# A half pass moved to the end of a mixture-of-experts kernel, with the residual carried into PSUM by identity products

**Trace summary.** The page is one execution under the profiler, slowest core; times in us unless marked ns, Lnnn a source line. Parts: engine busy times, 40 slices in busy tenths (PEclk is TensorE's granted clock), DMA queues, the critical chain, the costliest instruction groups (busy, mean ns, idle before and its releaser), DMA issues.

```text
span 1234.8 us, 16060 instructions
## 1 busy us (share of the span) xinstructions
PE 1181.4 (96%) x6446; PEld 676.2 (55%) x6447; DVE 396.6 (32%) x651; ACT 225.7 (18%) x388; POOL 80.9 (7%) x242
## 2 busy tenths in 40 slices
PE   7999999999999999899999999999999998999986
PEld 6999999985435354344434343535435353543532
DVE  4648586755233423021212111121212111221123
ACT  4533672133101010000101010101101010110111
POOL 4100000010201001101100010101011010100000
PEclk9999999999999999899999999999999999999998
DMA  6543226588999999999999999999999999999993
GB/s 228 155 165 109 100 86 246 189 311 320 426 428 426 429 426 427 425 425 428 426 429 426 428 423 421 404 403 424 428 427 428 427 427 427 428 427 428 426 424 143
DMA packets 51854, 443.69 MB, mean 359 GB/s; under 512 B 4956, under 2 KB 5052, under 8 KB 23040
## 3 DMA queue, kind: packets, MB, share of 16 engines
q1 hardware_dynamic: 50512, 439.43, 86.1%
q0 software_dynamic: 1264, 3.20, 1.0%
HBM read 440.63 MB, written 1.98 MB: 358 GB/s over the span
## 4 chain that ended last, share of the span: by engine, by line
PE 78%; DMA 17%; DVE 2%; issue 2%; SPq 1%; ACT 0%; POOLq 0%; POOL 0%; DVEq 0%; ACTq 0%
PE ps L1581 26%; PE ps L1635 18%; DMA wexp<-in_w_gate_up_dram 14%; PE ps L1498 7%; PE ps L1249 7%; PE ps L1250 7%; PE ps L1251 7%; DMA wexp<-in_w_down_dram 2%; PE ps L1514 1%; PE ps L1515 1%; PE ps L1548 1%; PE ps L1596 1%; PE ps L1349 1%; DMA raw<-in_w_in_dram 1%; PE ps L1506 1%
## 5 line engine op out<-in xcount | busy, mean ns | idle before, releaser
L1581 PE MATMUL ps<-wexp,xt 128*64 128x512 f32 (+1 forms) x2368 | 474.6, 601 | 23.3 <-DMA wexp<-in_w_gate_up_dram 17.9
L1581 PEld LDWEIGHTS ps<-wexp,xt 128*64 128x64 f32 (+1 forms) x2368 | 152.8, 132 | 315.8 <-issue 315.4
L1635 PE MATMUL ps<-wexp,act_t 128*64 128x512 f32 (+1 forms) x1184 | 232.5, 597 | 7.0 <-issue 3.2
L1635 PEld LDWEIGHTS ps<-wexp,act_t 128*64 128x64 f32 (+1 forms) x1184 | 87.8, 132 | 138.5 <-issue 138.4
L1163 DVE TENSOR_TENSOR y<-y,ps 128x1024 f32<-128x1024 f32 x51 | 60.8, 1219 | 219.6 <-PE ps L1515 217.6
L753 ACT ACTIVATE g<-g 128x512 f32<-128x512 f32 x33 | 20.8, 630 | 553.5 <-DVE g L1177 553.5
L1249 PE MATMUL ps<-act_h,split 128*128 128x384 f32 x352 | 117.9, 335 | 0.0
L1251 PE MATMUL ps<-act_h,split 128*128 128x384 f32 x352 | 117.6, 334 | 0.0
L1250 PE MATMUL ps<-act_l,split 128*128 128x384 f32 x352 | 117.6, 334 | 0.0
L1498 PEld LDWEIGHTS ps<-pick,xn 128*128 128x128 f32 x768 | 91.1, 196 | 14.8 <-issue 14.8
L1498 PE MATMUL ps<-pick,xn 128*128 128x128 f32 x768 | 94.1, 283 | 1.8 <-POOL pick L533 1.8
(11 more groups left out here) (303 smaller groups left out, 810.9 us busy)
## 6 DMA issues: line engine op xcount, KB each, us to landing
wexp<-in_w_gate_up_dram SPq DMA_DIRECT2D x106, 2048.0 KB, 21.9
wexp<-in_w_down_dram SPq DMA_DIRECT2D x52, 2048.0 KB, 23.0
wexp<-in_w_gate_up_dram SPq DMA_DIRECT2D x44, 1024.0 KB, 18.3
wexp<-in_w_down_dram SPq DMA_DIRECT2D x22, 1024.0 KB, 8.2
raw<-in_w_in_dram SPq DMA_DIRECT2D x20, 1024.0 KB, 5.1
raw<-in_w_proj_a_dram SPq DMA_DIRECT2D x4, 1024.0 KB, 5.7
raw<-in_w_out_dram SPq DMA_DIRECT2D x4, 1024.0 KB, 5.0
raw<-in_w_proj_b_dram SPq DMA_DIRECT2D x2, 1024.0 KB, 6.8
```

The lines of the kernel that those rows point to most:

```text
L1581: i_ = pe.matmul(ps[s0:s0 + w, b, :], xt[:, k, s0:s0 + w], wexp[place(k, x) % RINGS][:, at_:at_ + UC], start=k == 0, stop=k == CB - 1)
L1635: i_ = pe.matmul(ps[s0:s0 + w, 6 + c, :], act_, wexp[place(CB + m, x) % RINGS][:, D * kk + UC * c:D * kk + UC * c + UC], start=k == 0, sto ...
```

**Starting point.**

- median time: 1236.97 us
- time of the profiled execution: 1236.51 us
- its span: 1234.8 us
- TensorE busy: 1181.4 us, 96% of the span
- VectorE, ScalarE, GpSimd busy: 396.6, 225.7, 80.9 us
- read from HBM: 440.63 MB
- rate in most slices of the expert part: 424 to 429 GB/s
- rate from 1194 to 1200 us: 427 GB/s
- matmuls of gate-up / of down, share of the chain that ended last: 26% / 18%

**Task.**

```python
x = x + mix
x = x + moe(rms_norm(x, norm2_g))       # top 4 of 32; for one expert:
    gu = hb @ w_gate_up[e] + b_gate_up[e]          # 1024 -> 2048
    gate, up = gu[:, :1024], gu[:, 1024:]
    gate = minimum(gate, 7.0); up = clip(up, -7.0, 7.0)
    act = (up + 1.0) * (gate * sigmoid(1.702 * gate))
    out = act @ w_down[e] + b_down[e]              # 1024 -> 1024
    y[token] += out * gate_of(token, e)
y = x * rsqrt(mean(x * x) + 1e-6) * final_norm_g
```

**Change tried.** The half pass becomes the last unit, and the pair before it is loaded in units of 1 MB. The rows of `y` enter the six combine banks by products with the identity matrix ahead of the combine, which then adds to them; the six additions on VectorE are gone. Squares are summed by ScalarE from the banks for two token tiles, and for the third VectorE uses bn_stats; one square root serves all three, and the final product reads the banks. The order of the combine changes.

```diff
-         + [((SOLO_RANK,), SOLO)] + [(r, PAIR) for r in PAIR_RANKS[5:10]] + [((HALF_RANK,), HALF)] + [(r, PAIR) for r in PAIR_RANKS[10:12]])
+         + [((SOLO_RANK,), SOLO)] + [(r, PAIR) for r in PAIR_RANKS[5:12]] + [((HALF_RANK,), HALF)])
-FINE = (0, SOLO_AT, SOLO_AT + 1)
+FINE = (0, SOLO_AT, SOLO_AT + 1, LAST - 1)
-LAST_ORDER = ((0, 0), (1, 0), (0, 1), (1, 1), (2, 0), (2, 1))
+LAST_ORDER = ((0, 0), (1, 0), (2, 0), (0, 1), (1, 1), (2, 1))
...
 @block.scalar, after the last pass
-            for n, (t, c) in enumerate(LAST_ORDER):
-                act.wait_ge(last_added, n + 1)
+            n = 0
+            for i, (t, c) in enumerate(LAST_ORDER):
+                if t == 2:
+                    continue
+                act.wait_ge(last_combined, i + 1)
                 if n >= 2:
                     act.wait_ge(sq3, n - 1)
-                act.activation(squares3[:, n % 2], y[:, t, UC * c:UC * c + UC], ACT.Square,
+                act.activation(squares3[:, n % 2], ps[:, 2 * t + c, :], ACT.Square,
                                accum_out=rt[:, 32 + TT * c + t:33 + TT * c + t]).then_inc(sq3, 1)
-                if n == 4:
-                    act.wait_ge(r3_in, 1)
-                    act.activation(rt[:, 40:42], rt[:, 44:46], ACT.Sqrt).then_inc(r3_out, 1)
-            act.wait_ge(r3_in, 2)
-            act.activation(rt[:, 42:43], rt[:, 46:47], ACT.Sqrt).then_inc(r3_out, 1)
+                n += 1
+            act.wait_ge(r3_in, 1)
+            act.activation(rt[:, 40:40 + TT], rt[:, 44:44 + TT], ACT.Sqrt).then_inc(r3_out, 1)
...
 @block.vector, after the last pass
-            for n, (t, c) in enumerate(LAST_ORDER):
-                dve.wait_ge(last_combined, n + 1)
-                dve.tensor_tensor(y[:, t, UC * c:UC * c + UC], y[:, t, UC * c:UC * c + UC], ps[:, 2 * t + c, :], ALU.add).then_inc(last_added, 1)
-            last_stats(slice(0, 2), 4)
+            def gain(t, cs):
+                dve.scalar_tensor_tensor(out=y[:, t, cs], in0=ps[:, 2 * t:2 * t + 2, :].rearrange("p a b -> p (a b)")[:, cs],
+                                         scalar=rt[:, 40 + t:41 + t], in1=fnb[:, cs], op0=ALU.mult, op1=ALU.mult).then_inc(out_final[t], 1)
+            for c in range(2):
+                dve.wait_ge(last_combined, TT * c + TT)
+                i_ = dve.bn_stats(bn[:, c, :], ps[:, 4 + c, :])
+            link(i_)
+            link(dve.bn_aggr(bnm[:, 0, :], bn[:, 0:2, :].rearrange("p t k -> p (t k)")))
+            link(dve.scalar_tensor_tensor(out=rt[:, 46:47], in0=bnm[:, 0, 0:1], scalar=bnm[:, 0, 0:1], in1=bnm[:, 0, 1:2],
+                                          op0=ALU.mult, op1=ALU.add))
+            dve.tensor_scalar(rt[:, 46:47], rt[:, 46:47], RMS_EPS, None, ALU.add)
+            dve.wait_ge(sq3, 4)
+            link(dve.tensor_tensor(rt[:, 44:46], rt[:, 32:34], rt[:, 32 + TT:34 + TT], ALU.add))
+            link(dve.tensor_scalar(rt[:, 44:46], rt[:, 44:46], 1.0 / D, RMS_EPS, ALU.mult, ALU.add))
+            dve.reciprocal(rt[:, 44:44 + TT], rt[:, 44:44 + TT]).then_inc(r3_in, 1)
             dve.wait_ge(fnb_loaded, 16)
-            gain(0, slice(0, D), 1)
-            last_stats(slice(2, 3), 6)
-            gain(1, slice(0, D), 1)
+            dve.wait_ge(r3_out, 1)
+            gain(0, slice(0, D))
+            gain(1, slice(0, D))
             for c in range(2):
-                gain(2, slice(UC * c, UC * c + UC), 2)
+                gain(2, slice(UC * c, UC * c + UC))
...
 @block.tensor
+            def keep_tokens(t, c):
+                pe.matmul(ps[:, 2 * t + c, :], ident[:], y[:, t, UC * c:UC * c + UC], start=True, stop=False)
 def experts_pass, after the gate-up products
+                if last:
+                    pe.wait_ge(y_added, it * TT + TT)
+                    keep_tokens(2, 0)
+                    keep_tokens(2, 1)
                 turn(it, 0, fine, 2 if half else 1)
+                if last:
+                    pe.wait_ge(up_clipped, it * 2 + 2)
+                    keep_tokens(1, 0)
                 if not half:
                     turn(it, 1, fine)
+                if last:
+                    keep_tokens(1, 1)
 in the down loop, after both k of a step m
+                    if last and m == 0:
+                        keep_tokens(0, 0)
+                        keep_tokens(0, 1)
 after the last pass
-                pe.matmul(o, pick_tg[:, t * P:(t + 1) * P], out_h[:, UC * c:UC * c + UC], start=True, stop=False)
+                pe.matmul(o, pick_tg[:, t * P:(t + 1) * P], out_h[:, UC * c:UC * c + UC], start=False, stop=False)
                 pe.matmul(o, pick_tg[:, t * P:(t + 1) * P], out_l[:, UC * c:UC * c + UC], start=False, stop=True).then_inc(last_combined, 1)
```

More of the change, by code:

```diff
@@ L291, in hawk_gmlp_moe_streaming_step @@
         pick_early, xt_first, gates_first = sem("pick_early"), sem("xt_first"), sem("gates_first")
-        last_mm, last_high, last_low, last_combined, last_added = (
-            sem("last_mm"), sem("last_high"), sem("last_low"), sem("last_combined"), sem("last_added"))
+        last_mm, last_high, last_low, last_combined = (
+            sem("last_mm"), sem("last_high"), sem("last_low"), sem("last_combined"))
         sq3, r3_in, r3_out, out_final, stored = (
@@ L410, in load_pass @@
                         sp.dma_start(wexp[slot][:], exp_two(ids[x], m)[:, 0:2 * D]).then_inc(exp_landed[slot], 16)
-                        sp.dma_start(wexp[slot + 1][:], exp_two(ids[x], m)[:, 2 * D:4 * D]).then_inc(last_gate_up, 16)
+                        if x == len(ids) - 1:
+                            for z in range(len(ids)):
+                                sp.dma_start(wexp[slot + 1 - 2 * (x - z)][:], exp_two(ids[z], m)[:, 2 * D:4 * D]).then_inc(last_gate_up, 16)
                         continue
```

**Outcome.** Run time stayed within half a per cent, up by 0.28%.

The kernel became slower: 1240.12 us (median of 14 runs, 1237.31 to 1242.31) against 1236.32 us before (14 runs beside them, 1233.88 to 1237.56). The ratio is 1.0028, with a 95% interval of 1.0020 to 1.0035, so about 3.5 us. The profiled execution of after took 1238.82 us and has a span of 1237.1 us, that of before 1236.51 and 1234.8: the two traces show 2.3 us of the difference.

A forecast was written before the change was run, and what follows sets the result against it. Bound at its end first by the weight stream (about 427 GB/s), then TensorE. Down stage ending 1219.7 against 1220.3, or 2 to 3 us earlier, plus 0.5 to 1 us behind: together 1 to 4 us, 1235.0 us, 8 in 10 within 1231.8 to 1237.8.

The forecast's parts named there:

- the new end: Behind the down stage: six additions (3.68 us) go, three bn_stats steps, the statistics wait and gains stay; 0.5 to 1 us back.
- The step that failed: Single expert's gate-up: its last data comes at about 1204.9, so gate-up ends at about 1206 instead of 1199.3.
- The steps between: Clip, Silu, product, transposes about 3.3 us, two identity products 0.87 each, bank clearing: until about 1211; then down 7.0 plus 1.7.
- The forecast of 2 us: Whole kernel: 1 to 4 us faster together, 1235.0 us predicted; faster by over 0.2% given 0.42.
- 0.6 us at the down stage: End of the down products: about 1219.7 us against 1220.3 before.
- data that lands earlier: Single expert's last gate-up data: if it lands earlier, the down stage ends 2 to 3 us earlier.
- The clock stays at 1.00: Last unit on TensorE: identity products fill the idle time in which the clock fell, so full clock is expected.
- What I named as the way to slower: Late gate-up idles TensorE, clock drops, down and identity products at half speed: some 5 us more, about 1240; slower 0.11.

**Why the prediction was wrong.**

The prediction was 1235.0 us, 1 to 4 us faster, with 0.11 for slower. The kernel is 3.5 us slower.

**The main cause.** A single expert (the half pass) brings 12 MB of weights, 29.5 us of the stream at 427 GB/s, but as the last unit it holds TensorE for 32.9 us from its first gate-up product (1190.1 us) to its last down product (1223.0 us), and TensorE waits for no weights in all that time. The pair that stood last before held it for 55.2 us (1165.1 to 1220.3, three waits for data included), less than the 59 us that its 24 MB take the stream. The stream was nearly dry at 1214 us in both traces; the down stage ended 6.3 us behind that with the pair last and 9.0 us with the single expert last. With the order and its 1 MB loads alone, without the identity products, the kernel took 1239.27 us (ratio 1.0026). With the identity products and the new end alone, and the pair last, it took 1235.5 us (0.9995). Leaving 2 MB of the stream out changed nothing that can be told (1239.79 us); leaving 3.4 us of products out of the last unit took 2.35 us off its stretch, and the kernel took 1238.21 us where the changed kernel took 1240.12.

**The step that failed** is the one that put the end of the single expert's gate-up at about 1206 us, right behind its last data, which should come at about 1204.9. Gate-up ended at 1208.8. The data was nearly on time: it landed at 1205.4. One gate-up step, the products with 1 MB of weights, takes 1.72 us, so the step on that data could have ended at 1207.1; the 1206 had room for only part of it. The other 1.7 us are TensorE's, which was not there to take the data: at 1201.7 it still had four of the eight gate-up steps, 7.1 us, before it. I had timed the data and not asked when TensorE would be done with what stands ahead of it in the unit: from 1190.1 to 1208.8 it did eight steps of 1.7 to 1.9 us (14.2 us), the biases (1.1 us) and the combine of the pair before (3.2 us), 18.6 us in all, while the first and the last of this gate-up data landed 15.7 us apart (1189.7 and 1205.4). What TensorE does ahead of the unit is not part of it: with 3.9 us less gather there, the unit's first data was waited for instead, and the unit took 32.9 us as before.

Every later time of the prediction is early by this: the down stage began at 1214.0 and not at 1211, and ended at 1223.0 and not at 1219.7. The steps between were about right: 5.2 us from gate-up to the down stage where about 5 had been foretold, and 9.0 for the down stage with its two identity products where 8.7 had been. Had TensorE kept up with the data, the down stage would have ended at about 1221.3 (1205.4, 1.7, 5.2 and 9.0 added up, an estimate from this trace), still 1.0 us behind the 1220.3 of before. So of the 2.7 us by which it ended later, 1.7 are TensorE's lag. The other 1.0 would have been left without it: the last gate-up data landed about 0.5 us later than the down data that the pair had waited for (1204.8 us), and 15.9 us of work stand behind it, against 15.4 behind that.

The forecast of 2 us was also more than its working gave, 0.6 us at the down stage and 0.5 to 1 us behind it. The rest hung on data that lands earlier, for which there was no reason; it landed 0.5 us later.

**What held.** The clock stays at 1.00 where it had been 0.54 before, as foretold, and with the pair last and the identity products in its wait this repays the two identity products inside the down stage. With the single expert last and no identity products, TensorE idled 2.44 and 0.69 us, its clock was 0.79 in the next 5 us, a mixture of the levels of 1.2 and 2.4 GHz, and eight down steps took 8.17 us. The page "TensorE: Matmul & The Clock Gate" of the Trainium skill, in its part on the HAM clock gate, says that the throttled state is the default and activity releases it. The trace of before agrees: behind waits of 1.31 and 2.34 us the clock was 0.54 from 1205 to 1210 us, and with products all the time it was 1.00 from 1210 us on. The new end was foretold as 0.5 to 1 us shorter and is 0.5 us shorter.

**What I named as the way to slower**, a fall of the clock, did not happen: that the time came near the 1240 named for it is luck. The mechanism that did it, TensorE falling behind the stream in a last unit that it cannot do at the stream's pace, stood in none of my terms, and 0.11 for slower was too little.

**The 1 MB units.** They do slow the stream: from 1113 to 1165 us it ran at 421 to 422 GB/s in the five traces with this pair in 1 MB units and at 427 to 428 in the three without, 0.7 us over that stretch. They still pay, since less work stands behind the last wait; in 2 MB units the changed kernel took 1244.83 us. The page "DMA: Bandwidth & Descriptors" of the Trainium skill gives 341 GB/s for a transfer of 1 MB issued from GpSimd, in its table of measured bandwidth. Here the loads are issued from SyncE and queue behind each other (26.5 us from issue to landing for the one that TensorE last waited for, where 1 MB at 421 GB/s takes 2.5), and the trace shows 421.

**What stays open.** The two traces explain 2.3 us of 3.5. The profiled execution of after is 1.3 us under the median of its kernel, and where the pair's last gate-up data arrives differs between executions (1165.05 us in it, 1166.1 to 1169.2 in the other kernels with the single expert last). With the last 2 MB not loaded it came 4.1 us later, and the end came later by the same, 57.92 us behind it in both: what differs between these two executions lies ahead of the last wait. Whether the stream is on the whole later in this order, by more than the 0.7 us of the 1 MB units, was not settled.

**What to carry to other kernels.**

Before a small unit is moved to the end of a streamed kernel, compare TensorE's time for it, with everything that is done in its shadow (the combine and the biases of the unit before), with the stream's time for its bytes. If TensorE needs longer, 32.9 against 29.5 us here, where the pair had needed 55.2 against 59, the stream's last byte no longer matters, and work that hid in a wait elsewhere lies on the path. Place two timetables side by side, when the data comes and when the engine is free to take it, and take the later one at every step.

**What was not expected of the hardware.**

Products put into an engine's wait can cost nothing that can be told: with the pair last, six identity products of 0.86 us each, 5.2 us of TensorE's time, together with the new end, which is 0.5 us shorter, left the kernel at 0.9995 of its time (0.9985 to 1.0005). Four of them lay in the wait, and the clock that had been 0.54 between 1205 and 1210 us stayed at 1.00. And cutting work moved the end by little where data stood close behind: 3.9 us less gather gave 0.7 us in the median, within the spread, because 2.55 us of new waits for weights took most of its place.
